# FFN up projection of a hybrid layer: 128-column weight blocks as four 32-column matmuls on the PSUM quadrants

### What is the reference?

```python
D_MODEL, SEQ, D_FF, FFN_CONV = 1024, 512, 2816, 3

x = x + jnp.concatenate([o_a, o_b, o_c, o_d], axis=-1) @ w_out     # four mixers
h = rmsnorm(x, norm2_g)
gate, val = jnp.split(causal_dwconv(h @ ffn_w_up, ffn_conv_w), 2, axis=-1)
x = x + (jax.nn.silu(gate) * val) @ ffn_w_down
return rmsnorm(x, final_norm_g)
```

### Which lines change?

Each 128 x 128 block of up weights is multiplied as four matmuls of 32 stationary columns, whose outputs go to PSUM partitions 0, 32, 64 and 96 of the same columns. The strips of one `k` are issued together, then those of the next `k`. The activations move as 66 columns; the padding to 96, its clearing by GpSimd and the wait for it are gone. The PSUM layout that VectorE reads is 4 x 66 columns in place of 4 x 96.

```diff
-FFN_COLS = 96
+STRIP = 32
...
-        h2T = mok[:].rearrange("p a t -> p (a t)")[:, 0:KD * FFN_COLS].rearrange("p (k t) -> p k t", k=KD)
+        h2T = mok[:].rearrange("p a t -> p (a t)")[:, 0:KD * WIN].rearrange("p (k t) -> p k t", k=KD)
...
+            def strips(out, lhsT, rhs, start=True, stop=True):
+
+                for at in range(0, lhsT.shape[-1], STRIP):
+                    ins = mm(out[at:at + STRIP], lhsT[:, at:at + STRIP], rhs, start, stop)
+                return ins
...
-            pe.wait_ge(cols_clear, 1)
             for g in range(UPG):
...
                 for m in range(4):
                     for k in range(KD):
-                        ins = mm(bank(4 + g % 2, FFN_COLS, FFN_COLS * m), weights_at(u, L * k + P * m, P), h2T[:, k],
-                                 k == 0, k == KD - 1)
+                        ins = strips(bank(4 + g % 2, WIN, WIN * m), weights_at(u, L * k + P * m, P), h2T[:, k],
+                                     k == 0, k == KD - 1)
                 ins.then_inc(up_done, 1)
...
-                up = bank(4 + g % 2, 4 * FFN_COLS).rearrange("p (m t) -> p m t", m=4)[:, :, 0:WIN]
+                up = bank(4 + g % 2, 4 * WIN).rearrange("p (m t) -> p m t", m=4)[:, :, 0:WIN]
...
-            pool.wait_ge(pv_done, H)
-            pool.memset(h2T[:, :, WIN:], 0.0).then_inc(cols_clear, 1)
```

More of the change, by code:

```diff
@@ L421, in hybrid_core @@
             "out_product", "x2_ready", "x2_squares", "h2_transposed", "h2_by_scalar", "h2_by_vector"))
-        up_done, up_scaled, up_tap, up_mid, up_conv, up_silu, g_ready, row_diag, row_ps, row_ready, cols_clear, down_done = (
+        up_done, up_scaled, up_tap, up_mid, up_conv, up_silu, g_ready, row_diag, row_ps, row_ready, down_done = (
             sem(n) for n in ("up_in_psum", "up_scaled", "up_first_tap", "up_second_tap", "up_conv_done", "up_silu", "g_ready",
-                             "norm_diagonal2", "norm_row_ps", "norm_row_ready", "padding_clear", "down_done"))
+                             "norm_diagonal2", "norm_row_ps", "norm_row_ready", "down_done"))
         x3_sq, x3_sum, x3_fac, y_ready = (sem(n) for n in ("x3_squares", "x3_sums", "x3_factor", "out_ready"))
```

### What did one profiled run look like?

How to read it: one execution, slowest core, us unless ns; L and a number is a source line. 1 busy time by engine, 2 the same in 40 slices (tenths; PEclk the granted TensorE clock), 3 DMA queues, 4 the chain that set the end, 5 groups by cost and what they waited for, 6 DMA issues and landing times.

```text
span 380.8 us, 5609 instructions; the slowest of 8 cores (375.3 to 380.8 us)
## 1 busy us (share of the span) xinstructions
PE 358.2 (94%) x2302; PEld 278.2 (73%) x2302; DVE 149.2 (39%) x359; ACT 112.1 (29%) x247; POOL 60.2 (16%) x122
## 2 busy tenths in 40 slices
PE   5999896789999999999999989999899999999994
PEld 1446343577999996788999866566499999999531
DVE  3975668343353016432022874332204234234200
ACT  2524571614211301121134485222222121121201
POOL 9300799310010000000410440000000000000000
PEclk9699998597699999999999999999989999999998
DMA  6997063300000004000501309901999999997001
GB/s 137 337 365 256 0 223 102 121 0 0 2 0 2 0 17 205 2 0 2 220 2 57 166 6 298 377 12 49 312 313 343 329 319 351 339 341 318 2 0 28
DMA packets 6325, 56.64 MB, mean 149 GB/s; under 512 B 859, under 2 KB 859, under 8 KB 2845
## 3 DMA queue, kind: packets, MB, share of 16 engines
q1 hardware_dynamic: 6301, 56.30, 43.9%
HBM read 56.03 MB, written 0.26 MB: 148 GB/s over the span
## 4 chain that ended last, share of the span: by engine, by line
PE 79%; DVE 10%; ACT 4%; issue 4%; POOL 1%; DMA 1%; SPq 0%; DVEq 0%; ACTq 0%; POOLq 0%
PE ps L634 75%; PE ps L733 3%; DVE hT L1364 1%; DMA hT<-frame 1%; DVE q L1443 1%; PE ps L699 1%; DVE arena L1588 1%; ACT arena L1075 1%; DVE gkv L1326 1%; DVE arena L1591 1%; DVE gq L1326 1%; DVE rows L1454 1%; DVE rows L1463 0%; DVE utok L1459 0%; DVE arena L1581 0%
## 5 line engine op out<-in xcount | busy, mean ns | idle before, releaser
L634 PE MATMUL ps<-hT,ring 128*128 128x512 f32 (+3 forms) x288 | 78.1, 425 | 4.9 <-DVE hT L1364 3.7
L634 PEld LDWEIGHTS ps<-hT,ring 128*128 128x128 f32 (+1 forms) x288 | 41.9, 191 | 34.1 <-issue 32.3
L634 PEld LDWEIGHTS ps<-arena 128*128 128x128 f32 x448 | 55.6, 197 | 5.7 <-DVE gkv L1533 2.7
L634 PE MATMUL ps<-arena 128*128 128x64 f32 (+1 forms) x448 | 56.8, 278 | 1.3 <-DVE gkv L1533 1.3
L634 PE MATMUL ps<-mok,arena 128*128 128x96 f32 x320 | 36.2, 275 | 0.0
L634 PEld LDWEIGHTS ps<-mok,arena 128*128 128x128 f32 x320 | 36.0, 192 | 0.0
L634 PE MATMUL ps<-ring,hT 128*128 128x256 f32 x128 | 32.1, 404 | 0.0
L1050 ACT ACTIVATE arena<-ps 64x512 f32<-64x512 f32 x24 | 14.2, 591 | 55.6 <-PE ps L733 55.3
L634 PEld LDWEIGHTS ps<-ring,hT 128*128 128x128 f32 x128 | 25.4, 205 | 3.5
L1514 DVE TENSOR_TENSOR arena<-ps,const 128x512 f32<-128x512 f32 x12 | 8.3, 692 | 48.3 <-PE ps L634 48.3
L1296 ACT ACTIVATE magz<-const,vec 128x64 f32<-128x64 f32 x44 | 11.8, 338 | 43.3 <-DVE const L1641 43.3
(11 more groups left out here) (300 smaller groups left out, 476.9 us busy)
## 6 DMA issues: line engine op xcount, KB each, us to landing
ring<-weights SPq DMA_DIRECT2D x11, 2048.0 KB, 20.0
arena<-weights SPq DMA_DIRECT2D x8, 2048.0 KB, 24.5
hT<-weights SPq DMA_DIRECT2D x2, 2048.0 KB, 25.2
hT<-frame SPq DMA_DIRECT2D x8, 256.0 KB, 7.7
ring<-weights SPq DMA_DIRECT2D x4, 512.0 KB, 9.2
rot<-weights SPq DMA_DIRECT2D x2, 1024.0 KB, 16.4
s5w<-weights SPq DMA_DIRECT2D x2, 1024.0 KB, 20.3
const<-constants SPq DMA_DIRECT2D x1, 1610.0 KB, 14.2
```

The costliest lines, as they stand in the source:

```text
L634: return pe.matmul(out, lhsT, rhs, start=start, stop=stop)
```

### How fast was the old version?

| what | value |
|---|---|
| time, median of 3 runs | 382.84 us (380.36 to 405.16) |
| time of the profiled execution | 382.54 us |
| its span, slowest core (of 375.3 to 380.8) | 380.8 us |
| PE (matmul) busy | 358.2 us, 94%, 2302 records |
| PEld (weight load) busy | 278.2 us, 73%, 2302 records |
| DVE / ACT / POOL busy | 149.2 / 112.1 / 60.2 us |
| read from HBM | 56.03 MB |
| chain that ended last | PE 79%, DVE 10%, ACT 4%, issue 4% |

### Did it help?

New time over old: 1.0976, so slower.

The changed kernel takes 418.76 us (median; 416.88 to 421.6) against 382.2 us for the kernel before: 1.0976 times as long, 95% interval 1.0939 to 1.1012. Its profiled execution took 421.6 us, with a span of 419.8 us on the slowest core. The medians of all executions are 384.64 us (two strips of 64 columns), 440.4 us (32-column strips with 96 columns), 462.5 us (whole blocks with 66 columns) and 619.8 us (more instructions).

A forecast was written before the change was run, and what follows sets the result against it. TensorE's issue rate, then the last weights, were taken as the bound: projection ends near 332 us, down projection 20 us to 352, tail about 6, span 358, time 360, plus 2 for waits: 362 us, range 356 to 376.

The forecast's parts named there:

- the rate of 20 ns a record: Up projection: strips issue at 20 ns a record, as in the S5 output, so it takes 56.3 us, not 80.5.
- the projection's length goes straight to the end: After the up projection, down projection and tail follow directly; its loss or gain reaches the end unless something else ends last.
- strips on different column groups overlap: Up projection: four strips cost 80 ns where the block costs 111; the down projection's two halves also overlap over longer stretches.
- the way to the other side: Up projection: issuing 5,632 TensorE instructions limited to 30 ns a record, projection 84.5 us, kernel 387 us; slower given 0.08.
- The weights' own arrival: Weights issued from 263.24 us on, 28.3 MB at about 320 to 337 GB/s, can't land before some 349 us.

The follow-up runs named there:

- more instructions: The kernel before, whole blocks and 96 moving columns kept, with 16 waits on a long-reached semaphore after each up matmul; 611.04 us profiled, median of all executions 619.8 us.

### Why was the prediction wrong?

The prediction was 362 us, from 356 to 376 us, with a chance of 0.82 for faster; the kernel took 418.76 us, 36.6 us more than the 382.2 us before.

**The main cause: TensorE waits for its own instructions.** Four strips in place of one block make four times the matmul and weight-load instructions, 2,816 pairs in the projection for 704. The instruction queue brings them in packets of 128 pairs. In the changed kernel TensorE ran out after its first 212 records; from then on it stood still after each batch of 128, 21 times, 53.5 us in all, and each time resumed 1.3 to 1.6 us after the next packet had landed. While weights were loaded at some 320 GB/s a packet came about every 7.06 us (6 batches from 281.70 to 324.05 us), so a batch of 128 records took 7.06 us whose matmuls need 2.06 us at full clock. The matmuls themselves took 63.7 us, 16.9 less than before; with the stalls the projection took 117.2 us, 36.6 more than before. With the weight transfers nearly taken away, and the strips unchanged, a packet came every 3.73 us, the projection took 79.9 us, and the kernel 381.15 us. With two strips of 64 columns, half the instructions of four, there were 10 stalls, the projection took 78.7 us and the kernel 383.58 us, no different from before.

The Trainium skill, "Runtime: NRT & Kernel Launch", section "Instruction fetch mechanics", says that an engine's instructions are refilled in blocks of 256 and that the cost of crossing a block is mostly hidden. This case's trace agrees on the block, 128 matmuls with their 128 weight loads between stalls, and not on the rest: here crossings cost 53.5 us.

**The step that failed** is the rate of 20 ns a record. It came from 32 records of the same shape that the output of one mixer (S5) issues in one go, and was multiplied by 2,816. The rate itself was no mistake: the first 212 records of the changed projection went at 15.7 ns each. But both are bursts out of instructions that were already there. Over the whole projection a record cost 41.6 ns (117.2 us by 2,816), twice the forecast. A rate from a burst holds for as many instructions as lie ready, and 32 records with their weight loads are a quarter of one packet.

**What was right.** That the projection's length goes straight to the end held: 36.6 of the 39.0 us by which the span grew are the projection's. That strips on different column groups overlap held too, as long as instructions lay ready. And the way to the other side that the prediction named, fetching the instructions beside saturated weight transfers, was the one taken; it was given 30 ns a record and 387 us, by a guess, and 0.08 for slower, where 41.6 ns and 418.76 us were measured. The page before the change held what would have sized it: 18 packets of the instruction queue for 2,302 pairs of records, 128 pairs each. At one record per 111 ns a packet lasts 14 us; at the 20 ns that were forecast, 2.6 us. Whether a packet could come every 2.6 us was the question to ask; in the changed kernel no two batches began less than 3.3 us apart.

**What didn't matter.** The weights' own arrival, by which the sum expected the projection and the down projection to be held at about 349 us, never came into play: the slots were given back so late that from 324 us on the weights moved at about 200 GB/s for want of a free one, and the last of them, issued at 368.78 us, landed 5.1 us later, 17 us before the projection ended.

**The clock is not the cause, though it fell.** The mean granted clock in the projection was 0.77, against 0.98 before. But the period of a batch didn't follow it: the batch that began at 335.61 us needed 3.38 us for its records, and the next began 4.70 us after it; that one needed only 2.06 us, and yet its successor began 5.65 us after it. With the strips alone, at 96 columns, the clock was higher (0.84), the bursts longer by 15.3 us in all, the stalls shorter by 12.3 us, and the kernel took 422.07 us. After the projection the clock did cost something: the 3.3 us more to the end of the span, with the down projection at a mean of 0.86, 1.00 before.

**The other half of the change**, 66 moving columns without the padding, gains nothing by itself: with whole blocks a record takes 114 ns at full clock (111 with 96 columns), and the projection then ran at half the clock, 149.7 us, the kernel 454.1 us. So the padding columns in the kernel before weren't waste.

**What sets the 7.06 us.** A packet's transfer begins only after the batch before it has started, so no second packet is on its way meanwhile, and a period is the sum of three spans. Beside the weights these are 4.68 us until the transfer begins, 0.94 us for it, and 1.44 us from its landing to the next batch; with the weight transfers nearly taken away they are 1.20, 1.14 and 1.38 us, 3.73 us together. So the weights lengthen the wait for the transfer's beginning, and not the transfer. Open: why it begins that late. Weights fill about 95% of the DMA engines' time in that stretch; whether the packet stands behind them or waits elsewhere wasn't tried.

### What carries over to other kernels?

Before a matmul is split into smaller ones, divide the instructions that TensorE will issue by the time they will take: 128 matmul records with their weight loads were one packet here, and a packet came about every 3.7 us with hardly any other transfers and every 7 us beside full weight transfers, so a stretch of records faster than some 30 ns, or 55 ns beside weights, ran out of instructions. Don't take a sustained rate from a short burst in the trace; look for a stretch of several hundred instructions. In a trace, stalls on "issue" at a constant count of instructions, with a packet of the instruction queue just ahead of each resumption, are the sign.

### What was not expected of the hardware?

Dropping 30 idle padding columns from each whole-block matmul halved the clock: 1.00 for the first 8 records, then 0.50 for 148.8 us, with PE busy all the time. The Trainium skill, "TensorE: Matmul & The Clock Gate", section "Why this matters for your kernels", advises to keep TensorE continuously busy for the full clock. In this case's trace that was not enough: by the profile PE was busy for all of the 148.83 us, and the clock stayed at the lower of its two levels; with 96 moving columns, also busy throughout, it was 0.98.

Strips on four column groups started a record every 14.5 ns (32 records each 0.46 us, from 273.46 us on), with weights arriving in SBUF at 315 GB/s, as long as instructions were there.
